# A hybrid encoder block in f32 on one core: x also loaded with the feature on the partition for the first norm, gate weights first in the queue

**Profiler page.** How to read it: one execution, slowest core, us unless ns; L and a number is a source line. 1 busy time by engine, 2 the same in 40 slices (tenths; PEclk the granted TensorE clock), 3 DMA queues, 4 the chain that set the end, 5 groups by cost and what they waited for, 6 DMA issues and landing times.

```text
span 1846.2 us, 23124 instructions
## 1 busy us (share of the span) xinstructions
PE 1835.1 (99%) x8602; PEld 1541.2 (83%) x8602; DVE 1045.5 (57%) x1087; ACT 831.8 (45%) x995; POOL 64.2 (3%) x59
## 2 busy tenths in 40 slices
PE   9999999999999999999999999999999999999998
PEld 7888888888888888999998888888888888888886
DVE  5555565555556556655557665555555555546546
ACT  6444444444443444555555445443444444444344
POOL 0000000000000000000009000000000000000000
PEclk9999999999999999999999999999999999999999
DMA  8556556555555555564555456556556556555552
GB/s 312 192 183 200 185 184 202 182 191 195 184 195 190 187 198 173 165 194 160 163 174 177 140 171 210 190 183 202 183 185 201 182 192 194 184 193 190 189 198 92
DMA packets 176898, 344.53 MB, mean 187 GB/s; under 512 B 5984, under 2 KB 31456, under 8 KB 176736
## 3 DMA queue, kind: packets, MB, share of 16 engines
q1 hardware_dynamic: 176864, 344.07, 56.8%
HBM read 341.95 MB, written 2.10 MB: 186 GB/s over the span
## 4 chain that ended last, share of the span: by engine, by line
PE 99%; issue 0%; DMA 0%; DVE 0%; ACT 0%; SPq 0%; POOLq 0%; POOL 0%; DVEq 0%
PE ps L319 32%; PE ps L321 32%; PE ps L320 32%; PE ps L325 2%; PE ps L450 0%; PE ps L534 0%; PE ps L545 0%; DMA raw<-in_g 0%; PE ps L463 0%; PE ps L421 0%; PE ps L420 0%; PE ps L419 0%; DVE x L861 0%; DVE proj L1047 0%; DVE w_lo L812 0%
## 5 line engine op out<-in xcount | busy, mean ns | idle before, releaser
L812 DVE TENSOR_TENSOR w_lo<-raw,w_hi 128x1024 fp32r<-128x1024 f32 x656 | 812.8, 1241 | 762.4 <-ACT w_hi L613 761.2
L613 ACT ACTIVATE w_hi<-raw 128x1024 fp32r<-128x1024 f32 x656 | 695.2, 1061 | 972.8 <-PE ps L321 970.6
L319 PE MATMUL ps<-w_hi,xT_hi 128*128 128x512 f32 (+1 forms) x1856 | 718.3, 387 | 0.5 <-DVE w_lo L812 0.5
L321 PE MATMUL ps<-w_hi,xT_lo 128*128 128x512 f32 (+1 forms) x1856 | 713.3, 384 | 0.0
L320 PE MATMUL ps<-w_lo,xT_hi 128*128 128x512 f32 (+1 forms) x1856 | 713.1, 384 | 0.0
L319 PEld LDWEIGHTS ps<-w_hi,xT_hi 128*128 128x128 f32 x1856 | 348.6, 188 | 63.8 <-issue 1.9
L321 PEld LDWEIGHTS ps<-w_hi,xT_lo 128*128 128x128 f32 x1856 | 348.5, 188 | 63.3
L320 PEld LDWEIGHTS ps<-w_lo,xT_hi 128*128 128x128 f32 x1856 | 348.7, 188 | 61.7
L319 PE MATMUL ps<-w_hi,hT_hi 128*128 128x512 f32 x640 | 249.1, 389 | 0.0
L321 PE MATMUL ps<-w_hi,hT_lo 128*128 128x512 f32 x640 | 249.0, 389 | 0.0
L320 PE MATMUL ps<-w_lo,hT_hi 128*128 128x512 f32 x640 | 249.0, 389 | 0.0
(11 more groups left out here) (100 smaller groups left out, 526.0 us busy)
## 6 DMA issues: line engine op xcount, KB each, us to landing
raw<-in_u SPq DMA_DIRECT2D x88, 1024.0 KB, 5.1
raw<-in_d SPq DMA_DIRECT2D x88, 1024.0 KB, 4.9
raw<-in_g SPq DMA_DIRECT2D x87, 1024.0 KB, 5.1
raw<-in_w_in SPq DMA_DIRECT2D x48, 896.0 KB, 4.6
raw<-in_w_out SPq DMA_DIRECT2D x16, 1024.0 KB, 4.9
out<-proj SPq DMA_DIRECT2D x8, 256.0 KB, 2.4
x<-in_x SPq DMA_DIRECT2D x3, 512.0 KB, 9.5
raw<-in_g SPq DMA_DIRECT2D x2, 512.0 KB, 5.5
```

The costliest lines, as they stand in the source:

```text
L319: pe.matmul(out, xh, wh, start=first and j == 0, stop=False)
L321: mm = pe.matmul(out, xl, wh, start=False, stop=last and j == 1)
L613: act.activation(dst, raw[:, s, (k % 2) * HALF:(k % 2 + 1) * HALF], ACT.Copy).then_inc(hi_ready, 1)
L812: dve.tensor_tensor(w_lo[:, k % LEAD, :, :].rearrange(flat), raw[:, k // 2, (k % 2) * HALF:(k % 2 + 1) * HALF], f32(w_hi[:, k % LEAD, :, : ...
```

**Old kernel.**

| what | value |
|---|---|
| median of 3 runs | 1848.09 us (1847.88 to 1848.19) |
| profiled execution, its own time | 1848.02 us |
| its span | 1846.2 us |
| TensorE matmul busy | 1835.1 us (99%) |
| VectorE busy | 1045.5 us (57%) |
| ScalarE busy | 831.8 us (45%) |
| chain of waits that ended last | PE 99%, all else under 0.5% each |
| moved by DMA | 344.53 MB, mean 187 GB/s |

**Reference program.**

```python
def rms_norm(x, w):
    return x * lax.rsqrt(jnp.mean(x * x, axis=-1, keepdims=True) + EPS) * w

def swiglu(h, w_gate, w_up, w_down):
    return (jax.nn.silu(h @ w_gate) * (h @ w_up)) @ w_down

x = x + 0.5 * swiglu(rms_norm(x, norm_ffn1_w), ffn1_w_gate, ffn1_w_up, ffn1_w_down)
x = x + head_group_mixer(rms_norm(x, norm_mix_w), w_in, attn_sinks, ret_gn_w, w_out)
x = x + 0.5 * swiglu(rms_norm(x, norm_ffn2_w), ffn2_w_gate, ffn2_w_up, ffn2_w_down)
return rms_norm(x, norm_final_w)
```

**Change tried.** The host also hands over x transposed (`xT_d`, feature on the partition). It is loaded into space of `proj` that is free at this time, in the same five column pieces; ScalarE and VectorE read their first-norm xT from there in place of PSUM, and the TensorE transposes of the first norm are gone. The first gate weights are the first two loads of the sync queue, and the other pieces of xT alternate with the remaining gate weights; x itself follows in four loads of 512 columns behind them, and the identity behind that. The norm weights and the first two pieces of xT are issued from ScalarE's queue. Halves 0 and 1 of the first gate product (`EARLY`) run in another order: all hi by hi products, then those with the weights' lo part, then those with x's lo part, each group behind its own wait. Splits of the first four halves now stand ahead of the matching xT; the squares for the mean and the first silu come one half later. TensorE's warm-up is 14 products in one run, where it was 8, and twice 3 between the transposes.

```diff
--- before.py
+++ after.py
@@ -58,8 +58,9 @@
 LATE = 2
 
 
-X_PIECES = [(0, 2), (2, 4), (4, 8), (8, 12), (12, 16)]
-X_PIECE_OF_PAIR = [next(i for i, (a, b) in enumerate(X_PIECES) if a <= 2 * p < b) for p in range(PAIRS)]
+XT_PIECES = [(0, 2), (2, 4), (4, 8), (8, 12), (12, 16)]
+XT_PIECE_OF_PAIR = [next(i for i, (a, b) in enumerate(XT_PIECES) if a <= 2 * p < b) for p in range(PAIRS)]
+EARLY = 2
 
 ALU = mybir.AluOpType
 ACT = mybir.ActivationFunctionType
@@ -145,6 +147,7 @@
         y_raw = probsT[:, 1, :].rearrange("p (t c) -> p t c", t=T)
         y = att
 
+        xT_raw = proj[:].rearrange("p t c -> p (t c)")[:, 0:KT * SEQ].rearrange("p (k s) -> p k s", k=KT)
         final_w = proj[:, 0, 0:D]
         normed = proj[:, :, D:2 * D]
         ps = ctx.enter_context(nc.psum_tensor("ps", [P, 8, W], F32))
@@ -154,8 +157,10 @@
         raw_loaded = [sem(f"raw_loaded{s}") for s in range(RAW)]
         first_half_loaded = sem("first_half_loaded")
         zeros_ready = sem("zeros_ready")
-        x_loaded = [sem(f"x_loaded{n}") for n in range(len(X_PIECES))]
-        consts_loaded = sem("consts_loaded")
+        xT_loaded = [sem(f"xT_loaded{n}") for n in range(len(XT_PIECES))]
+        x_loaded = [sem(f"x_loaded{n}") for n in range(ND)]
+        ident_loaded = sem("ident_loaded")
+        norms_loaded = sem("norms_loaded")
         mix_consts = sem("mix_consts")
         fw_loaded = sem("fw_loaded")
         hi_ready = sem("hi_ready")
@@ -227,7 +232,7 @@
 
         def x_bank(norm, p):
 
-            return (2, 3, 4, 5, 6, 7, 2, 3)[p] if norm == FFN1 else (0, 1, 2, 3, 4, 5, 2, 3)[p]
+            return (0, 1, 2, 3, 4, 5, 2, 3)[p]
 
         def f32(ap):
             return ap.bitcast(F32)
@@ -262,7 +267,7 @@
                     load(g, s, rows(ffn_w[f][2], i * W, s * W))
 
             def load_ffn(f):
-                load_ffn_in(f, G_FFN[f], 0, 2 * (f == 0))
+                load_ffn_in(f, G_FFN[f], 0, RAW * (f == 0))
                 if f == 0:
                     for t, t_d in ((sinks, sinks_d), (gn_w, gn_d), (cos, cos_d), (sin, sin_d), (decay, decay_d)):
                         sp.dma_start(t[:], t_d).then_inc(mix_consts, 16)
@@ -277,17 +282,18 @@
                 load_ffn_down(f, G_FFN[f] + 3 * NF - 1, NF - 1)
 
             xv = x_d.rearrange("(t p) c -> p t c", p=P)
-            sp.dma_start(ident[:], ident_d).then_inc(consts_loaded, 16)
-            sp.dma_start(norms[:], norms_d).then_inc(consts_loaded, 16)
-            for i, (kt0, kt1) in enumerate(X_PIECES):
-                cols = slice(kt0 * P, kt1 * P)
-                sp.dma_start(x[:, :, cols], xv[:, :, cols]).then_inc(x_loaded[i], 16)
-                if i < 2:
-                    sp.dma_start(raw[:, 0, i * HALF:(i + 1) * HALF].rearrange("p (k c) -> p k c", k=2),
-                                 g1[2 * P * i:2 * P * (i + 1), 0:W].rearrange("(k p) c -> p k c", p=P)
-                                 ).then_inc((first_half_loaded, raw_loaded[0])[i], 16)
-                if i == 2:
-                    load(0, 1, rows(g1, 4 * P, 0))
+            for i in range(2):
+                sp.dma_start(raw[:, 0, i * HALF:(i + 1) * HALF].rearrange("p (k c) -> p k c", k=2),
+                             g1[2 * P * i:2 * P * (i + 1), 0:W].rearrange("(k p) c -> p k c", p=P)
+                             ).then_inc((first_half_loaded, raw_loaded[0])[i], 16)
+            for s in range(1, RAW):
+                kt0, kt1 = XT_PIECES[s + 1]
+                sp.dma_start(xT_raw[:, kt0:kt1, :], xT_d[:, kt0:kt1, :]).then_inc(xT_loaded[s + 1], 16)
+                load(0, s, rows(g1, 4 * P * s, 0))
+            for n in range(ND):
+                cols = slice(n * W, (n + 1) * W)
+                sp.dma_start(x[:, :, cols], xv[:, :, cols]).then_inc(x_loaded[n], 16)
+            sp.dma_start(ident[:], ident_d).then_inc(ident_loaded, 16)
             load_ffn(0)
             with sp.Fori(0, NI) as b:
                 for s in range(4):
@@ -321,22 +327,38 @@
                         mm = pe.matmul(out, xl, wh, start=False, stop=last and j == 1)
                 mm.then_inc(half_used, 1)
 
+            def early_half(k):
+
+                pe.wait_ge(hi_ready, k + 1)
+                pe.wait_ge(xT_hi_ready, k + 1)
+                outs = [ps[:, B_GATE + t, :] for t in range(T)]
+                for j in range(2):
+                    for t in range(T):
+                        pe.matmul(outs[t], xT_hi[:, 2 * k + j, t * P:(t + 1) * P], w_hi[:, k % LEAD, j, :],
+                                  start=k == 0 and j == 0, stop=False)
+                pe.wait_ge(lo_ready, k + 1)
+                for j in range(2):
+                    for t in range(T):
+                        pe.matmul(outs[t], xT_hi[:, 2 * k + j, t * P:(t + 1) * P], w_lo[:, k % LEAD, j, :],
+                                  start=False, stop=False)
+                pe.wait_ge(xT_lo_ready, k + 1)
+                for j in range(2):
+                    for t in range(T):
+                        mm = pe.matmul(outs[t], xT_lo[:, 2 * k + j, t * P:(t + 1) * P], w_hi[:, k % LEAD, j, :],
+                                       start=False, stop=False)
+                mm.then_inc(half_used, 1)
+
             def turn(bank, col, src):
                 return pe.transpose(ps[0:src.shape[1], bank, col:col + P], src, ident[:])
 
             def turn_x(norm, p):
 
                 n = p // 2
-                if norm == FFN1:
-                    pe.wait_ge(x_loaded[X_PIECE_OF_PAIR[p]], 16)
-                elif p % 2 == 0:
+                if p % 2 == 0:
                     pe.wait_ge(x_added, {MIX: X_FFN[0] + 4 * (NF - 1), FFN2: X_OUT + 4}[norm] + n + 1)
                 bank = x_bank(norm, p)
 
-                if norm == FFN1:
-                    if p >= 6:
-                        pe.wait_ge(xT_lo_ready, p - 6 + 1)
-                elif n == 3:
+                if n == 3:
                     pe.wait_ge(xT_lo_ready, PAIRS * norm + p - 4 + 1)
                 elif (norm, p) == (MIX, 0):
                     pe.wait_ge(silu_done, T * NF)
@@ -358,10 +380,13 @@
 
 
                 for k in range(8):
+                    if norm == FFN1 and bank == B_GATE and k < EARLY:
+                        early_half(k)
+                        continue
                     if norm is not None and bank == B_GATE:
                         pe.wait_ge(xT_lo_ready, PAIRS * norm + k + 1)
                     half(g, k, xT_hi, xT_lo, 2 * k, bank, k == 0, k == 7)
-                    if norm is not None and bank == B_GATE and (0 if norm == FFN1 else 2) <= k < 6:
+                    if norm == FFN2 and bank == B_GATE and 2 <= k < 6:
                         turn_x(norm, k + 2)
                     if h_of is not None and k == 1:
                         turn_h(*h_of)
@@ -425,6 +450,8 @@
                 norm = (FFN1, FFN2)[f]
                 wide(norm, G_FFN[f], B_GATE)
                 wide(norm, G_FFN[f] + 1, B_UP)
+                if f == 0:
+                    pe.wait_ge(ident_loaded, 16)
 
                 def step(i, last=False):
                     g = 3 * i + (G_FFN[f] - 1)
@@ -559,11 +586,7 @@
                     pe.matmul(ps[:, 0, :], junk[:, 0, 0:P], junk[:, 0, :], start=True, stop=True)
 
             pe.wait_ge(zeros_ready, 1)
-            warm_up(8)
-            pe.wait_ge(consts_loaded, 32)
-            for p in range(2):
-                turn_x(FFN1, p)
-                warm_up(3)
+            warm_up(14)
             ffn(0)
             in_projection()
 
@@ -617,11 +640,14 @@
                     split(g, k + LEAD)
 
             def xT(norm, p):
-                act.wait_ge(xT_turned, PAIRS * norm + p + 1)
+                if norm == FFN1:
+                    act.wait_ge(xT_loaded[XT_PIECE_OF_PAIR[p]], 16)
+                else:
+                    act.wait_ge(xT_turned, PAIRS * (norm - MIX) + p + 1)
                 for j in range(2):
                     kt = 2 * p + j
-                    a = act.activation(xT_hi[:, kt, :], ps[:, x_bank(norm, p), j * SEQ:(j + 1) * SEQ],
-                                       ACT.Copy, scale=norms[:, norm, kt:kt + 1])
+                    src = xT_raw[:, kt, :] if norm == FFN1 else ps[:, x_bank(norm, p), j * SEQ:(j + 1) * SEQ]
+                    a = act.activation(xT_hi[:, kt, :], src, ACT.Copy, scale=norms[:, norm, kt:kt + 1])
                 a.then_inc(xT_hi_ready, 1)
 
             def square(norm, n, t, count):
@@ -633,8 +659,7 @@
 
             def squares(norm, n):
                 if norm == FFN1:
-                    for p in range(2):
-                        act.wait_ge(x_loaded[X_PIECE_OF_PAIR[2 * n + p]], 16)
+                    act.wait_ge(x_loaded[n], 16)
                 else:
                     act.wait_ge(x_added, {MIX: X_FFN[0] + 4 * (NF - 1), FFN2: X_OUT + 4,
                                           FINAL: X_FFN[1] + 4 * (NF - 1)}[norm] + n + 1)
@@ -662,9 +687,11 @@
                     if 1 <= k < 5:
                         xT(norm, k + 3)
```

(35 more changed lines are left out.)

**Predicted.** TensorE, busy for 99% of the span, was taken to set the end. Dropped transposes 1.7 us plus earlier half 2 0.9 us made 2.6 us, with a slightly earlier landing 3.1 us: 1845.0 us, between 1842.8 and 1847.0.

**Effect.** About level: a run takes 0.2% less time than it did.

| | before | after |
|---|---|---|
| median of 19 runs each | 1848.32 us | 1844.64 us |
| lowest to highest | 1847.88 to 1849.78 us | 1844.29 to 1845.04 us |
| profiled execution, its own time | 1848.02 us | 1844.38 us |
| its span | 1846.2 us | 1842.6 us |

The changed kernel is 3.7 us faster: a ratio of 0.998, with a 95% interval of 0.9973 to 0.9987. The forecast was 1845.0 us in a range of 1842.8 to 1847.0 us.

The account below looks back on a forecast made before the run.

Parts of the forecast that it names:

- TensorE bounds the kernel: Whole kernel: TensorE is busy for 99% of the span, so a microsecond saved in the first gate product should reach the end.
- The transposes behind halves 2 to 5: First gate product: dropping four transposes of x behind each of these halves saves 4 x 0.43 = 1.7 us.
- The sum: Head of the kernel: 1.7 us from dropped transposes plus 0.9 us from an earlier half 2, 2.6 us in all.
- Half 2 waits for raw buffer 1 to land: First gate product: buffer 1, behind about 3.2 MB, lands at about 12.1 us; after splits and xT_lo, half 2 begins near 15.3 us.
- The bytes moved by 8 us: Start of the loads: larger pieces issued from the start move an estimated 0.5 MB more at 8 us than 1.6 MB before.
- the lag between bytes moved and landing: Loads at the head: a landing lags its bytes by about 0.5 MB, taken from buffer 2 in the kernel before.
- a slightly earlier landing: Buffer 1's load at the head: landing slightly earlier raises the saving from 2.6 us to 3.1 us.
- Half of the head start: Before half 2: half 0 may run from about 7.4 us, but TensorE idles some 2 us, losing half the lead.
- The up weights, now behind 2 MB of x: Loads after the gate weights: later weights, the up weights behind x included, land ahead of their use.
- The strongest way to the other side: At half 2: idle time drops TensorE's clock and up weights come late, together 1852 us; chance of slower 0.04.

**Why the prediction was right.**

A half below is the product of 256 rows of a 512-column weight block, 12 matmuls; the first gate product is halves 0 to 7, and raw buffer 1 holds the weights of halves 2 and 3. The hi and lo parts are the two into which each f32 operand is split. The forecast was a small gain at the head of the kernel, 3.1 us. Measured were 3.7 us, with 3.6 us of it visible in the trace by the start of the second product. The main cause: TensorE sets the end, and it reaches the second product 3.62 us earlier (30.98 in place of 34.60 us), of which 1.95 us are transposes that no longer stand between products and 1.67 us an earlier start of half 2. Before, half 2 waited for operands that hung on the transposes behind half 0 (ScalarE idled 2.67 us for them); now it waits for raw buffer 1 to land, which comes sooner.

1. **TensorE bounds the kernel, and time saved at its head reaches the end.** Right. The lead at the second product was 3.62 us and the span got shorter by 3.6 us. With 0.5 MB more ahead of raw buffer 1, half 2 came 1.72 us later and the profiled execution took 1.76 us longer.

2. **The transposes behind halves 2 to 5 are worth 1.7 us.** Right, and a little low. With six groups of transposes put back into the changed kernel, half 2 began as early as without them (14.62 against 14.70 us) and half 8 came 1.90 us later. The sum took 3.21 - 2.78 us for a group. Halves 2 to 5 took 12.85 us before and 11.03 us after, which is 0.46 each; halves 6 and 7, from which the 2.78 us were taken, themselves took 5.57 us before and 5.44 us after. The first half behind a transpose starts slowly: the next product followed its first one in 0.32 us in place of 0.23. The transposes behind halves 0 and 1, of which the sum has no term, cost the changed kernel nothing, as they fill a wait. In the kernel before they were not free: half 2's hi split stood behind those after half 0, and half 2 began 0.14 us after its lo part was done (16.18 and 16.04 us). Their part in the 1.67 us was not measured by itself.

3. **Half 2 waits for raw buffer 1 to land, and that lands at about 12.1 us.** The wait was named rightly, the time was 0.75 us too late: the split of buffer 1 began at 11.35 us, hence half 2 at 14.51 us and not 15.3 us. That half 2 follows this landing was shown by the run with 0.5 MB more ahead of the buffer: its split came 1.72 us later, and so did half 2. The bytes moved by 8 us were well forecast (0.53 MB more, forecast 0.5). What was wrong was the lag between bytes moved and landing, put at 0.5 MB. It rested on a misread sum: at 18.32 us, when buffer 2 came in the kernel before, the slices add up to 5.7 MB and not 6.1, and the loads up to its end to 5.33 MB (5.4 in the forecast), so the lag was 0.3 to 0.4 MB. In the changed kernel 3.17 MB stand up to the end of buffer 1 and 3.50 MB had moved at 11.35 us: 0.33 MB. With a lag of 0.35 MB the forecast's own working gives about 11.5 us; with its 0.5 MB it gives 11.9 and not 12.1 us.

   The sum itself came to 2.6 us, and 0.5 us was put on top for "a slightly earlier landing", which no row gave. The landing was in fact earlier, for the reason above, so that 3.1 us came nearer to the measured 3.7 us than the working behind it deserved: that part was luck.

4. **Half of the head start is lost in that wait, TensorE idling some 2 us.** Too much. Half 0 was to begin at 7.4 us, a head start of 2.1 us, and half 2 only 0.9 us earlier than before. Half 0 began at 7.92 us, 1.60 us earlier, as it waited for the first piece of x transposed; half 2 was 1.67 us earlier, and TensorE idled 0.92 us before it. That idle time took what the missing transposes behind halves 0 and 1 would have given on top. Right in kind is that halves 0 and 1 could be done earlier than half 2 could use: with their products and waits put back in the order of before, half 0 began 0.89 us later and the kernel took 1844.64 us against 1844.55 us. The new order of these two halves is worth nothing at this load rate.

5. **The up weights, now behind 2 MB of x, are still in time.** Right, by 0.7 us only: the lo part of half 8's weights was ready at about 30.25 us for a use at 30.98 us. With the load of buffer 1 put ahead of the third piece of x transposed, half 2 came 0.3 us earlier, but these weights were ready only at about 30.9 us, half 8 began at 30.97 us, and the time did not get shorter.

6. **The strongest way to the other side, an idle TensorE that drops its clock, did not happen in the changed kernel**, whose idle time before half 2 was 0.92 us; all its 19 runs lie between 1844.29 and 1845.04 us. With 0.5 MB more ahead of buffer 1 and 2.71 us of idle time there, seven of 11 executions took some 1.6 us more than the other four and had a lower mean granted clock (0.997 or 0.998 in place of 0.999). The one that was profiled is of the four: from half 2 to half 8 it took 16.46 us, just as with 0.94 us of idle time. The Trainium skill, page "TensorE: Matmul & The Clock Gate", section "What's actually happening", says that the clock falls back when TensorE has been idle. The traces agree at the end of the kernel: in all eight the granted clock was 1.00 from 7 us up to the last matmul and 0.5 (the level of 1.2 GHz) only behind 1837 us, with no matmul left. No trace shows a fall at the head, and a mean of 0.998 also stands beside the fastest execution with the order of halves 0 and 1 put back (1844.25 us). That the clock cost those seven their 1.6 us is possible, not shown.

Not forecast was how much the rate of the first microseconds depends on the way the pieces are issued. With the norm weights and the first two pieces of x transposed back in the sync queue, ahead of and between the weight pieces, 1.75 MB had moved at 8 us against 2.06 to 2.13 MB, buffer 1 and half 2 came 0.9 us later, and the kernel took 0.8 us more, each set against the kernel before on its own chip. So of the 1.67 us by which half 2 is earlier, about 0.9 us hang on how the head of the queue is issued, by one trace; the rest was not separated into the transposes that half 2 no longer waits for and the bytes that come earlier. The Trainium skill, page "DMA: Bandwidth & Descriptors", section "Issuing engines are not separate DMA queues", says that starting DMAs from several engines saves only the sequencer's time to start them. That time differs here: the sync queue began to issue the 1 MB load of buffer 1 at 2.23 us in the changed kernel and at 3.60 us with all in one queue. Whether this alone makes the 0.9 us, or the order of the pieces too, was not separated.

**What to carry to other kernels.**

At the head of a kernel that is bound by TensorE, ask for each piece of work whether it stands before or behind the last wait for a load: ahead of it, work that fits the wait and that nothing behind it hangs on can come, go or be reordered at no cost (eight transposes took TensorE's idle time there from 0.94 to 0.27 us and half 2 stayed where it was); behind it every microsecond counts in full. Find that wait by adding up the bytes in the queue up to the buffer in question, against bytes moved so far in the DMA slices of the profile plus a measured lag (0.3 to 0.4 MB here). Add the slices with care: one too many put this forecast's sum 0.4 MB too high. And when a load is moved back in the queue to let another one pass, look at its own first use too: here 0.7 us were left.

**What the runs showed of the hardware.**

- The bytes moved in the first 8 us differed with the order and queue of the same loads: 2.05 to 2.13 MB in four traces with the changed kernel's order, 1.84 MB with the 1 MB load of buffer 1 ahead of a 0.5 MB piece of x transposed, 1.75 MB with the first pieces in one queue (one trace each, on other chips). Single slices say less: between 3 and 9 us they lay at 373 to 428 GB/s in one trace of the changed kernel and at 291 to 412 GB/s in another. From 10 us on all were at about 410 GB/s. The cause stays open.
- A load could be used when 0.3 to 0.4 MB more than all bytes up to its end had moved: 0.33 MB for buffer 1 in the changed kernel, 0.4 MB for buffer 2 in the kernel before.
- The first of two 0.25 MB loads issued from 1.21 us on from ScalarE's queue, behind the norm weights, was there only at 6.87 us, while 1 MB of weights and more from the sync queue moved beside it; half 0 waited for this small piece, not for its weights, whose hi split was done at 6.02 us.
- Four transposes between two halves cost TensorE 0.35 us up to the next product, and 0.09 us more on that product.
- An idle time of 2.71 us before half 2 did not slow what followed in the one trace that has it: 16.46 us for the next six halves, the same as behind 0.94 us.
